# A layer with 32 experts: the expert rows are added into one sum in DRAM by the scatter itself

## The diff under test

The gate of a slot now stands in the table, as float bits, where the scatter's row number stood. The eviction of y multiplies each row by it, in three instructions of 256 columns. The scatter goes to the token's own row of a tensor of 512 rows, with an addition; that tensor is filled with the residual h2 beforehand. Slots without a token have a spare row each to add to, instead of a row number out of bounds that is skipped. The tail loads 512 rows (2 MB) in place of 2048, and adds the biases; those are multiplied into four pairs of banks, and their weights are loaded ahead of the experts.

```diff
-        yk_d = nc.dram_tensor("expert_rows", [TOPK * SEQ, D], F32).ap()
+        acc_d = nc.dram_tensor("expert_sum", [SEQ + SPARE, D], F32).ap()
...
             for m in range(TT):
+                sp.wait_ge(h2_ready, m + 1)
+                sp.dma_start(acc_d[m * P:(m + 1) * P, :], h2[:, m, :]).then_inc(h2_out, 16)
                 sp.wait_ge(n2_ready, m + 1)
...
-            hold(piece_used, n_blocks * PIECES)
-            sp.dma_start(b_down[0:EXPERTS, :], bd_d).then_inc(bd_in, 16)
             hold(y_out, n_blocks * (16 * GRANULES))
             for m in range(TT):
-                if m >= 3:
-                    sp.wait_ge(o_sum, m - 2)
-                rows = yk_d.rearrange("(k t) d -> t k d", k=TOPK)[m * P:(m + 1) * P]
-                if 0 < m < TT - 1:
-                    sp.dma_start(yk[:, m % 3 * TOPK:(m % 3 + 1) * TOPK, :], rows).then_inc(yk_in[m % 3], 16)
-                else:
-                    for hf in range(2):
...
+                sp.dma_start(acc[:, m, :], acc_d[m * P:(m + 1) * P, :]).then_inc(acc_in[m], 16)
...
-            steps.done(g.memset(pad_tile, PAD * LANES))
+            g.iota(pads[:, :, 0], pattern=[[LANES, SPARE]], base=SEQ * LANES, channel_multiplier=0)
...
             def lane_rows():
-                return g.tensor_tensor(idx_next[:, :], idx_raw[:, :], lane_off[:, :], ALU.add)
+                g.tensor_tensor(nxt[:, :, 0], raw[:, :, 0], lane_off[:, :], ALU.add).then_inc(idx_moved, 1)
+                g.tensor_copy(nxt[:, :, 1].bitcast(F32), raw[:, :, 1].bitcast(F32)).then_inc(idx_moved, 1)
+
+            def keep_rows():
+                g.tensor_copy(now[:, :, 0], nxt[:, :, 0]).then_inc(idx_moved, 1)
+                g.tensor_copy(now[:, :, 1].bitcast(F32), nxt[:, :, 1].bitcast(F32)).then_inc(idx_moved, 1)
...
             def scatter():
                 for n in range(GRANULES):
-                    g.indirect_dma_start(out=yk_parts, in_=y_sb[:, n, :], in_offset=None,
+                    g.indirect_dma_start(out=acc_parts, in_=y_sb[:, n, :], in_offset=None,
                                          out_offset=bass.IndirectOffsetOnAxis(
-                                             ap=idx_now[:, 2 * n + 1:2 * n + 2].bitcast(U32), axis=0),
-                                         bounds_check=TOPK * SEQ * LANES - 1, oob_is_err=False).then_inc(y_out, 16)
+                                             ap=idx_now[:, 2 * n:2 * n + 1].bitcast(U32), axis=0),
+                                         bounds_check=(SEQ + SPARE) * LANES - 1, oob_is_err=True, compute_op=ALU.add
+                                         ).then_inc(y_out, 16)
...
-                a.copy(y_sb.rearrange("p g x -> p (g x)"), bank[:, 4:6, :].rearrange("p a b -> p (a b)")[:, 0:GRANULES * QUARTER]
-                       ).then_inc(y_ready, 1)
+                y = bank[:, 4:6, :].rearrange("p a b -> p (a b)")
+                for n in range(GRANULES):
+                    ins = a.activation(y_sb[:, n, :], y[:, n * QUARTER:(n + 1) * QUARTER], ACT.Copy,
+                                       scale=idx_now[:, 2 * n + 1:2 * n + 2].bitcast(F32))
+                ins.then_inc(y_ready, 1)
...
             def combine(m):
                 dve.wait_ge(bias_done, m + 1)
-                dve.wait_ge(yk_in[m % 3], 16 * (m // 3 + 1))
-                acc = h2[:, m, :]
-                for k in range(TOPK):
...
-                    ins = v.scalar_tensor_tensor(o_sb[m], yk[:, m % 3 * TOPK + k, :],
-                                                 gates[:, m * TOPK + k:m * TOPK + k + 1], acc, ALU.mult, ALU.add)
...
+                dve.wait_ge(acc_in[m], 16)
+                b = BIAS_BANK[m]
+                v.tensor_tensor(o_sb[m], acc[:, m, :], bank[:, b:b + 2, :].rearrange("p a b -> p (a b)"), ALU.add
+                                ).then_inc(o_sum, 1)
```

More of the change, by code:

```diff
@@ L54 @@
 LIST = 2 * EXPERTS
-PAD = 4096
+SPARE = EXPERTS * CAPACITY // P
 GU, DN = 8, 4
@@ L192, in build @@
         gm = view(late_a, 5696, TT, EXPERTS)
-        b_down = view(reg_x, 0, D)
+        b_down = view(moe_f, 6656, D)
         gT = view(late_a, 6848, TT, P)
@@ L201, in build @@
         act_h = [view(moe_f, 3712 + n * FF_BLOCKS * BLOCK, FF_BLOCKS, BLOCK) for n in range(2)]
-        yk = view(ring, 0, 3 * TOPK, D)
+        acc = view(ring, 0, TT, D)
         o_sb = [view(r, n * D, D) for r in (reg_b, reg_x) for n in range(2)]
@@ L238, in build @@
         idx_now = sb("idx_now", [P, GRANULES * 2], I32)
-        lane_off = sb("lane_off", [P, GRANULES * 2], I32)
+        lane_off = sb("lane_off", [P, GRANULES], I32)
         bank = ctx.enter_context(nc.psum_tensor("bank", [P, 8, 512], F32))
@@ L278, in build @@
         gate_raw, up_ready, lin_ready = sem("gate_raw"), sem("up_ready"), sem("lin_ready")
[L279 to L284, removed]
+        y_ready, y_out, y_room = sem("y_ready"), sem("y_out"), sem("y_room")
+        bd_in, gm_ready, gmT_done, gmT_ready, bias_done = (
+            sem("bd_in"), sem("gm_ready"), sem("gmT_done"), sem("gmT_ready"), sem("bias_done"))
+        acc_in, o_sum, o_ms, o_ready, out_out = (
+            [sem(f"acc_in{n}") for n in range(TT)], sem("o_sum"), sem("o_ms"), sem("o_ready"), sem("out_out"))
+        h2_out, gate_kept = sem("h2_out"), sem("gate_kept")
         sp_passed, pool_passed = sem("sp_passed"), sem("pool_passed")
@@ L300, in build @@
         LAST_TILE = [2, 3, 4, 5, 6, 7, 0, 1]
+        BIAS_BANK = [0, 2, 6, 4]
         HELD = [11, 11, 6, 2, 2, 2] + [0] * (PIECES - SLOTS)
@@ L396, in _ @@
             sp.dma_start(bias, bgu_d).then_inc(bias_in, 16)
+            sp.dma_start(b_down[0:EXPERTS, :], bd_d).then_inc(bd_in, 16)
             sp.wait_ge(list_ready, 1)
@@ L415, in _ @@
                     pieces(j, e)
-            hold(piece_used, n_blocks * PIECES)
-            sp.dma_start(b_down[0:EXPERTS, :], bd_d).then_inc(bd_in, 16)
             hold(y_out, n_blocks * (16 * GRANULES))
             for m in range(TT):
-                if m >= 3:
-                    sp.wait_ge(o_sum, m - 2)
-                rows = yk_d.rearrange("(k t) d -> t k d", k=TOPK)[m * P:(m + 1) * P]
-                if 0 < m < TT - 1:
-                    sp.dma_start(yk[:, m % 3 * TOPK:(m % 3 + 1) * TOPK, :], rows).then_inc(yk_in[m % 3], 16)
-                else:
-                    for hf in range(2):
-                        sp.dma_start(yk[:, 2 * hf:2 * hf + 2, :], rows[:, 2 * hf:2 * hf + 2, :]
-                                     ).then_inc(yk_in[0] if hf == 0 else yk_half[m // (TT - 1)], 16)
+                sp.dma_start(acc[:, m, :], acc_d[m * P:(m + 1) * P, :]).then_inc(acc_in[m], 16)
             for m in range(TT):
@@ L443, in _ @@
             steps.done(g.memset(pk[:, :], 0.0))
-            steps.done(g.memset(pad_tile, PAD * LANES))
+            steps.done(g.memset(pad_tile, 0))
+            steps.settled()
+            pads = pad_tile.rearrange("p (n t) -> p n t", t=2)
+            steps.done(g.iota(pads[:, :, 0], pattern=[[LANES, SPARE]], base=SEQ * LANES, channel_multiplier=0))
             steps.done(g.memset(blocks[:, :], 0))
@@ L463, in _ @@
             g.iota(v3[:, :, :, 0], pattern=[[P * LANES, TT], [0, TOPK]], base=0, channel_multiplier=LANES).then_inc(consts, 1)
-            g.iota(v3[:, :, :, 1], pattern=[[P * LANES, TT], [SEQ * LANES, TOPK]], base=0, channel_multiplier=LANES).then_inc(consts, 1)
             b2 = blocks[:, 0:2 * EXPERTS].rearrange("p (e t) -> p e t", t=2)
@@ L484, in _ @@
             pool.wait_ge(table_filled, 16)
-            pool.wait_ge(consts, 12)
+            pool.wait_ge(consts, 11)
             for m in range(TT):
@@ L490, in _ @@
                 pool.wait_ge(pos_ready, m + 1)
+                pool.wait_ge(gate_kept, m + 1)
                 for k in range(TOPK):
@@ L500, in _ @@
             n2_parts = n2_d.rearrange("t (l x) -> (t l) x", l=LANES)
-            yk_parts = yk_d.rearrange("t (l x) -> (t l) x", l=LANES)
+            acc_parts = acc_d.rearrange("t (l x) -> (t l) x", l=LANES)
+            raw, nxt, now = (x[:, :].rearrange("p (g t) -> p g t", t=2) for x in (idx_raw, idx_next, idx_now))
             def list_rows(base):
@@ L528, in _ @@
             pool.wait_ge(idx_in, 16 * LANES)
-            lane_rows().then_inc(idx_moved, 1)
-            pool.wait_ge(idx_moved, 1)
+            lane_rows()
+            pool.wait_ge(idx_moved, 2)
             gather()
@@ L534, in _ @@
             pool.wait_ge(x_in, 16 * GRANULES)
-            g.tensor_copy(idx_now[:, :], idx_next[:, :]).then_inc(idx_moved, 1)
-            pool.wait_ge(idx_moved, 2)
+            keep_rows()
+            pool.wait_ge(idx_moved, 4)
+            pool.wait_ge(h2_out, 16 * TT)
             pool.sem_inc(y_room, 1)
@@ L542, in _ @@
                 hold((idx_in, j * (16 * LANES) + 32 * LANES))
-                lane_rows().then_inc(idx_moved, 1)
-                hold((idx_moved, j * 2 + 3), (xT_ready, j + 1))
+                lane_rows()
+                hold((idx_moved, j * 4 + 6), (xT_ready, j + 1))
```

(35 more changed lines are left out.)

## What the kernel has to compute

```python
def moe_ffn(n, router_w, router_b, w_gate_up, b_gate_up, w_down, b_down):
    logits = (xt @ router_w + router_b).astype(jnp.float32)
    top_vals, top_idx = lax.top_k(logits, TOP_K)             # TOP_K = 4
    gates = jax.nn.softmax(top_vals, axis=-1).astype(n.dtype)
    ...
    def run_block(args):
        tok, g, e = args
        xb = xt[tok]
        gu = xb @ w_gate_up[e] + b_gate_up[e]
        glu = jnp.minimum(gu[:, :D_FF], SWIGLU_LIMIT)
        lin = jnp.clip(gu[:, D_FF:], -SWIGLU_LIMIT, SWIGLU_LIMIT)
        act = glu * jax.nn.sigmoid(SWIGLU_ALPHA * glu) * (lin + 1.0)
        return (act @ w_down[e] + b_down[e]) * g[:, None]
    ...
    out = jnp.zeros((n_tok, d), n.dtype).at[slot_tok].add(yb.reshape(rows, d))

h = h + hybrid_mixer(rms_norm(h, norm_mix_w), ...)
h = h + moe_ffn(rms_norm(h, norm_ffn_w), ...)
h = rms_norm(h, norm_final_w)                                # out: 512 x 1024 float32
```

## The kernel as it stood

| what | value |
|---|---|
| TensorE busy over the span | 1493.5 us (94%) |
| expert matmuls (L1397) | 1001.3 us busy, 17.2 us idle before them |
| bytes moved by DMA | 478.80 MB, mean 301 GB/s |
| GpSimd's software queue | 17.37 MB, 3.1% of 16 engines |
| SyncE's hardware queue | 461.13 MB, 71.6% of 16 engines |
| gather (L514) | 99 DMAs, 1049 ns of GpSimd each |
| scatter (L521) | 96 DMAs, 1003 ns of GpSimd each |

### One profiled run, no edit

One profiled execution on the slowest core, in us unless ns is written; L12 is line 12 of the kernel. 1 busy time (PEld: TensorE's weight loads), 2 busy tenths in 40 slices (PEclk: granted clock), 3 DMA queues, 4 the chain that ended last, 5 costly groups with the idle time before them and its releaser, 6 DMA issues.

```text
span 1592.8 us, 50092 instructions
## 1 busy us (share of the span) xinstructions
PE 1493.5 (94%) x21227; PEld 991.7 (62%) x21227; DVE 626.2 (39%) x1336; ACT 284.5 (18%) x385; POOL 311.4 (20%) x439
## 2 busy tenths in 40 slices
PE   6898999999997599999999999999999999999991
PEld 4897899876444256666666655566666666666650
DVE  5666888866023232223232222222332223232227
ACT  5442424343021001000100010001001000100011
POOL 1000000000002322222222222222232222222220
PEclk9998999999998699999999999999999999999995
DMA  3222222143426399999999999999999999999946
GB/s 118 78 81 106 106 105 96 62 161 129 185 83 215 141 407 414 411 417 414 416 417 414 414 398 409 418 415 416 416 412 415 416 411 410 419 417 415 416 173 256
DMA packets 80425, 478.80 MB, mean 301 GB/s; under 512 B 17122, under 2 KB 17706, under 8 KB 26258
## 3 DMA queue, kind: packets, MB, share of 16 engines
q1 hardware_dynamic: 66258, 461.13, 71.6%
q0 software_dynamic: 14144, 17.37, 3.1%
HBM read 469.95 MB, written 16.97 MB: 306 GB/s over the span
## 4 chain that ended last, share of the span: by engine, by line
PE 56%; DMA 5%; issue 2%; DVE 2%; POOL 2%; POOLq 0%; ACT 0%; ACTq 0%; SPq 0%
PE bank L1397 55%; DMA moe_f<-n_scratch,idx_next 2%; DMA expert_rows<-moe_f,idx_now 1%; DMA idx_raw<-slot_table 1%; PE bank L1437 1%; DVE reg_b L1139 1%; DVE reg_x L1139 1%; POOL idx_raw L506 0%; POOL moe_f L514 0%; POOL expert_rows L521 0%; DVE moe_f L1080 0%; ACT moe_f L721 0%; POOL slot_table L493 0%; DVE reg_x L1156 0%; DVE reg_b L1156 0%
## 5 line engine op out<-in xcount | busy, mean ns | idle before, releaser
L1397 PE MATMUL bank<-ring,moe_f 128*32 128x256 f32 x18432 | 1001.3, 380 | 17.2 <-DVE moe_f L1080 17.1
L1397 PEld LDWEIGHTS bank<-ring,moe_f 128*32 128x32 f32 x18432 | 613.8, 110 | 404.8 <-issue 29.8
L1103 DVE STREAM_TRANSPOSE moe_f<-bank 128x384 f32<-128x384 f32 x64 | 37.3, 583 | 561.7 <-PE bank L1397 561.7
L1169 PE MATMUL bank<-n_hi,w_hi 128*128 128x264 f32 (+2 forms) x640 | 199.3, 311 | 6.7 <-DVE w_lo L763 6.2
L1169 PE MATMUL bank<-n_lo,w_hi 128*128 128x264 f32 (+2 forms) x640 | 196.4, 307 | 0.0
L1169 PE MATMUL bank<-n_hi,w_lo 128*128 128x264 f32 (+2 forms) x640 | 196.1, 306 | 0.0
L521 POOL DMA_INDIRECT expert_rows<-moe_f,idx_now x96 | 96.3, 1003 | 308.5 <-ACT moe_f L721 289.0
L718 ACT ACTIVATE moe_f<-moe_f 128x384 f32<-128x384 f32 x64 | 33.5, 523 | 649.2 <-DVE moe_f L1106 649.2
L1169 PEld LDWEIGHTS bank<-n_hi,w_hi 128*128 128x128 f32 x640 | 121.4, 190 | 15.6 <-issue 9.0
L1169 PEld LDWEIGHTS bank<-n_lo,w_hi 128*128 128x128 f32 x640 | 121.5, 190 | 5.7 <-issue 0.5
L1169 PEld LDWEIGHTS bank<-n_hi,w_lo 128*128 128x128 f32 x640 | 121.4, 190 | 5.5
(11 more groups left out here) (208 smaller groups left out, 815.4 us busy)
## 6 DMA issues: line engine op xcount, KB each, us to landing
ring<-in_moe SPq DMA_DIRECT2D x384, 1024.0 KB, 13.5
ring<-in_w_in SPq DMA_DIRECT2D x24, 1024.0 KB, 5.6
ring<-in_w_out SPq DMA_DIRECT2D x10, 1024.0 KB, 6.9
ring<-acs_scratch SPq DMA_DIRECT2D x4, 1024.0 KB, 6.5
ring<-expert_rows SPq DMA_DIRECT2D x4, 1024.0 KB, 6.0
ring<-expert_rows SPq DMA_DIRECT2D x2, 2048.0 KB, 14.0
reg_vcs<-in_xT SPq DMA_DIRECT2D x4, 528.0 KB, 6.7
idx_raw<-slot_table POOLq DMA_DIRECT2D x132, 0.8 KB, 5.0
```

The lines of the kernel that those rows point to most:

```text
L1103: v.transpose(glu.rearrange("p b (g r) -> p g b r", g=GRANULES), gate).then_inc(gate_raw, 1)
L1169: ins = mm(out, w[:, n % 2, c * P:(c + 1) * P], x[:, c, first:first + width], start=c == 0 and m == 0, stop=c == KC - 1 and m == 2)
L1397: ins = mm(out[l * LANE:(l + 1) * LANE, g * QUARTER:(g + 1) * QUARTER], x[:, at, g * LANE:(g + 1) * LANE], w[:, l * QUARTER:(l + 1) * QUAR ...
```

## Timing with the edit

Run time went up by 7.0%.

The changed kernel takes 1706.36 us (median; 1705.19 to 1709.37), the kernel before 1595.31 us beside it: a ratio of 1.0702, with a 95% interval of 1.0691 to 1.0714. It is slower by 111 us.

A forecast was written before the change was run, and what follows sets the result against it. In the expert blocks TensorE (31.1 us a block) and full DMA engines bound the kernel, with the eviction-to-transpose chain nearly as long. 1593.3 + 53 (longer chain) - 19 (shorter tail) = 1627 us, range 1588 to 1672.

The forecast's parts named there:

- The small terms: In each expert block's chain: eviction of y from 0.80 to about 1.2 us, doubled index copies about 0.4 us together.
- the excess: In the expert blocks: chain 2.3 us longer, less 0.6 of slack, 1.7 us in each of 31 blocks: 53 us.

## Looking back

### Why the change was slower, and what the prediction missed

I had forecast 1627 us, in a range of 1588 to 1672: 53 us lost in the expert blocks and 19 us gained in the tail. Measured were 1706.4 us.

**The main cause.** The addition in the scatter makes a serial round trip longer that was already as long as a block. GpSimd goes from eviction to scatter, waits for its landing, fetches the next slot list, gathers, and VectorE transposes; the block after next can't begin earlier. Before the change this chain took 30.3 us beside blocks of 31.1 us; after it 38.1 us. Taking only the addition out of the changed kernel brought it from 1706.4 to 1584.4 us; keeping it and fetching the slot list during the landing brought it to 1604.3 us. Between them the two runs show that it is the addition, and that it costs mainly through the chain.

| | serial list | list during the landing |
|---|---|---|
| scatter adds | 1706.4 us | 1604.3 us |
| plain scatter | 1584.4 us | 1567.9 us |

Down the columns, the addition costs 122.0 us where the list is fetched after the landing, and 36.4 us where it is fetched during it. So about 86 us of its price go through the chain; the other 36 us stay when TensorE hardly waits for x any more, and go with weights that come late: 14.2 us more of waits for them, and matmuls that are busy 16.5 us longer at a granted clock of 1.00.

**Where the 111 us went.** Stalls of TensorE rose by 115.8 - 17.1 = 98.7 us; its matmuls took 1033.5 - 1001.3 = 32.2 us longer; the tail gained 20.3 us. That is 98.7 + 32.2 - 20.3 = 110.6 us, beside 109.4 us between the spans.

**The direction was right, and so was the place:** I expected a slower kernel, because the chain had a slack of under a microsecond and everything in it grew. The tail was forecast to gain 19 us and gained 20.3.

**The term that was mis-sized** is the adding scatter: I took 1.5 us more for its landing, a figure for which I had no measurement. Its landing wait grew from 5.17 to 10.20 us in a round ahead of a stall, 5.0 us more. Its issue, for which I took nothing, grew from 1003 to 1590 ns, 1.8 us more for the three DMAs. The small terms were right: 0.8 us forecast for evictions and copies; the eviction grew by 0.4 us, and all that is neither issue nor landing wait by 7.8 - 6.8 = 1.0 us. With a plain scatter in their company, 29.0 us of stalls were left where 17.1 had been.

**The reason that I gave for its size was wrong.** I counted the pad rows (slots without a token, skipped before and written now): 96 rows where about 64 were. Skipping them again, with the addition kept, took 1703.2 us against 1706.4, with intervals that overlap. The time goes with the addition, and with the packets that it makes: 14144 on the software queue with a plain scatter, 23360 with an adding one, whether 17.4 or 21.6 MB are moved. No run has the packets without the addition, so which of the two costs the time is open.

**The count was wrong too.** I charged the excess in each of 31 blocks. But block n+1 starts when block n is done and x is there, and x for it was set off by the eviction of block n-1: a stall delays no request that is already under way. So two blocks together take one chain and one block, here 38.1 + 33.4 = 71.5 us, beside 1601.80 - 1529.99 = 71.8 us in the trace, and TensorE stalls for 7.4 us here, in every second block. Half of the excess counts, not all. With the right excess of 38.1 - 31.1 = 7.0 us and my way of counting it would have been 217 us; the stalls and the slower matmuls came to 131.

**A cost that I left out** is TensorE's clock. In a stall of 7.4 us the granted clock falls from 1.00 to 0.50, and the 4 us after it run at that clock; the block behind a stall takes 33.4 us (1609.04 to 1642.46) instead of 31.1. The matmuls of the two blocks behind a stall take 64.4 us where 62.4 did. With 15 stalls of 5.0 us or more that were not there before, this is 30 of the 32.2 us above.

**I had also said that the added traffic meets full DMA engines. That held, but behind the chain.** With the list fetched during the landing, TensorE hardly waits for x any more, and then weights are late: blocks of 33.0 us, at 404 GB/s with the engines full. Without the addition as well the engines carry 418 GB/s, and blocks take 31.1 us again, 31.7 to 32.1 in the last seven. In the changed kernel TensorE has no waits for weights; its stalls give them time, at 371 GB/s on average between 1000 and 1600 us.

**Why the landing is longer** is not fully settled. It depends on what else the DMA engines do. In the changed kernel the wait is 10.20 us in the round with weights on the way, and 3.80 us in the next, in which the weight slots fill up during the stall (DMA traffic falls to 22 GB/s at 1611 to 1613 us). After the last block, with no weights left, it is 2.52 us, and 1.67 us with the addition taken out: there the addition adds 0.9 us to the wait, and 5.0 us beside weights. Here are the three lines of the changed kernel, then the one without the addition.

```profile
1588.43 0.19 POOL L512 COPY idx_now<-idx_next 128x3 int32<-128x3 int32 x1 [10.20 <-DMA expert_sum<-moe_f,idx_now]
...
1613.09 0.19 POOL L512 COPY idx_now<-idx_next 128x3 int32<-128x3 int32 x1 [3.80 <-DMA expert_sum<-moe_f,idx_now]
...
1683.56 0.19 POOL L512 COPY idx_now<-idx_next 128x3 int32<-128x3 int32 x1 [2.52 <-DMA expert_sum<-moe_f,idx_now]
...
1565.07 0.18 POOL L512 COPY idx_now<-idx_next 128x3 int32<-128x3 int32 x1 [1.67 <-DMA expert_sum<-moe_f,idx_now]
```

The Trainium skill, page "DMA: Bandwidth & Descriptors", section "Queues, rings and completion order", says that a DMA engine with work on several queues serves them in turn and changes only between packets. More packets in the scatter would then mean more turns behind weights. The packet counts and these waits agree with that; no run here counts the turns, so this part is argued and not shown.

### What to carry to other kernels

Before a transfer is made to do more, look whether somebody waits for its landing, and how much slack that whole round trip has beside the stage's own period: here 0.8 us of slack met a chain that grew by 7.8 us. If the round trip spans two blocks, its excess counts once in two blocks, and a stall may cost the matrix engine's clock on top. The cheap cure is in the order of requests: fetching what doesn't depend on the transfer (here a slot list) during its landing gave back 102 of 111 us (and 16.5 us with a plain scatter).

### What the runs showed of the hardware

- An indirect scatter of 128 pieces of 1 KB that adds took GpSimd 1590 ns to issue, a plain one 1003 to 1015 ns; whether a third of the rows was skipped made no difference (1587 ns).
- The wait for the landing after the last of three such DMAs was 10.2 us when adding and 5.2 us when not, beside a full weight stream; when adding it was 3.8 us where the stream ran dry on the way. After the last block, with no weights, it was 2.5 us when adding and 1.7 us when not.
- Adding scatters took throughput from full DMA engines: 404 GB/s at a busy share of 1.03, against 415 to 418 GB/s at 1.01 to 1.02 with plain ones.
